# Weight remainders of the second segment's projections: made by GpSimd instead of VectorE

### Which function is being tuned?

```python
h = rmsnorm(x, g_mix)
proj = h @ w_in                                  # 1024 x 3088: q|k|v, z, b, a, GLU
qkv = silu(causal_depthwise_conv(qkv_full, w_short))
g = -exp(a_log) * softplus(a_logit + dt_bias);  beta = sigmoid(b_logit)
o, s_new = gated_delta_rule(l2norm(q), l2norm(k), v, g, beta, s0)   # chunked, state decays by exp(g)
o = rmsnorm(o, g_o) * silu(z)
glu = glu_in[..., :CONV_CH] * sigmoid(glu_in[..., CONV_CH:])
cv = causal_depthwise_conv(conf_full, w_dw) + b_dw                  # 31 taps
cv = silu(group_layernorm(cv) * g_cln + b_cln)
x = x + concatenate([o, cv]) @ w_out
x = x + square(relu(rmsnorm(x, g_mlp) @ w_up)) @ w_down
x = x + (p_emb @ w_ple) * sigmoid(rmsnorm(x, g_ple) @ w_ple_gate)
y = rmsnorm(x, g_final)
```

### What was edited?

For the 25 projections of segment 1 the subtraction leaves VectorE's queue and stands in GpSimd's, at the same slot, ahead of that slot's decays and other work of that engine. It has a semaphore of its own, which TensorE waits for in place of VectorE's; VectorE's count is lowered by 25 for the jobs behind. `vector_load` no longer counts these subtractions, so the places of the convolution's taps are computed anew.

```diff
     def vector_load(h):
 
-        work = sum(job.kts / 4 for job in JOBS if 2 * job.j - 2 == h)
+        work = sum(job.kts / 4 for job in JOBS if 2 * job.j - 2 == h and not (job.s and job.kind in ("ab", "qkv", "gb", "ga", "z")))
...
+        w_lop = sem("w_lo_done_by_pool")
...
+        POOLED = [job.j for job in JOBS if job.kind in ("ab", "qkv", "gb", "ga", "z") and job.s]
+
+        def remainder_made(job):
+            if job.j in POOLED:
+                return w_lop, job.j - POOLED[0] + 1
+            return w_lod, job.j + 1 - (len(POOLED) if job.j > POOLED[-1] else 0)
...
         def _(pool):
...
+            def split_lo(job):
+                pool.wait_ge(w_hid, job.j + 1)
+                nc.gpsimd.tensor_tensor(w_lo[job.slot][:, 0:job.kts, 0:job.m], w_raw[job.slot][:, 0:job.kts, 0:job.m],
+                                        w_hi[job.slot][:, 0:job.kts, 0:job.m].bitcast(F32), ALU.subtract).then_inc(w_lop, 1)
+
             stages = {"dk": logits, "sc": key_norms, "lp": clear_blocks, "c1": decay, "sp": sample}
             for h in range(SLOTS):
+                if h % 2 == 0 and h // 2 + 1 in POOLED:
+                    split_lo(JOBS[h // 2 + 1])
                 for stage in SIDE[h]:
...
             def multiply(job, c, half=None):
...
                     if n == max(first, remainder):
-                        pe.wait_ge(w_lod, job.j + 1)
+                        pe.wait_ge(*remainder_made(job))
...
         def _(dve):
...
-                if h % 2 == 0 and h // 2 + 1 < len(JOBS):
+                if h % 2 == 0 and h // 2 + 1 < len(JOBS) and h // 2 + 1 not in POOLED:
                     split_lo(JOBS[h // 2 + 1])
```

### What did one profiled run look like?

One profiled execution on the slowest core, in us unless ns is written; L12 is line 12 of the kernel. 1 busy time (PEld: TensorE's weight loads), 2 busy tenths in 40 slices (PEclk: granted clock), 3 DMA queues, 4 the chain that ended last, 5 costly groups with the idle time before them and its releaser, 6 DMA issues.

```text
span 1560.2 us, 28024 instructions
## 1 busy us (share of the span) xinstructions
PE 1464.5 (94%) x11722; PEld 1278.0 (82%) x11722; DVE 985.0 (63%) x1713; ACT 702.2 (45%) x1089; POOL 65.1 (4%) x84
## 2 busy tenths in 40 slices
PE   5999988999999989999999999999999999999997
PEld 3787777889877767777777767789999999999986
DVE  4766998897665667789866546565433434344553
ACT  6655535545645224344232444565423324234554
POOL 0000100001000030010001000000000000000000
PEclk9999999999999989999999999999999999999999
DMA  7355434332225144332323124334233333233222
GB/s 224 95 142 141 109 116 134 98 98 84 55 85 110 50 108 121 92 100 86 105 72 86 42 79 124 108 96 136 82 93 84 93 84 94 83 91 89 83 85 78
DMA packets 282514, 153.46 MB, mean 98 GB/s; under 512 B 37428, under 2 KB 273132, under 8 KB 282381
## 3 DMA queue, kind: packets, MB, share of 16 engines
q1 hardware_dynamic: 282245, 151.15, 34.4%
q10 hardware_dynamic: 144, 0.52, 0.1%
HBM read 135.06 MB, written 17.00 MB: 97 GB/s over the span
## 4 chain that ended last, share of the span: by engine, by line
PE 65%; DVE 18%; ACT 8%; issue 4%; DMA 3%; SPq 1%; POOL 1%; DVEq 0%; ACTq 0%
PE ps L1390 57%; DVE of L2101 4%; DVE w_lo L1738 2%; PE ps L1537 1%; DVE Xp L2016 1%; DVE yb L1821 1%; DVE prod L2015 1%; ACT L1015 1%; PE ps L1561 1%; DMA Lp<-lt_dram 1%; DVE yb L1767 1%; ACT w_hi L1011 1%; DVE xT L1776 1%; DVE u_lo L1853 0%; DMA xin<-in_x_prompt 0%
## 5 line engine op out<-in xcount | busy, mean ns | idle before, releaser
L1011 ACT ACTIVATE w_hi<-w_raw 128x1024 fp32r<-128x1024 f32 (+3 forms) x258 | 231.8, 901 | 219.4 <-DMA w_raw<-in_w_down 112.8
L1738 DVE TENSOR_TENSOR w_lo<-w_raw,w_hi 128x1024 fp32r<-128x1024 f32 (+3 forms) x258 | 266.2, 1032 | 52.0 <-ACT w_hi L1011 50.9
L1390 PE MATMUL ps<-hh_hi,w_hi 128*128 128x256 f32 (+1 forms) x960 | 181.3, 331 | 8.0 <-DVE yb L1790 3.5
L1390 PE MATMUL ps<-hh_lo,w_hi 128*128 128x256 f32 (+1 forms) x960 | 178.4, 326 | 0.0
L2101 DVE SCALAR_TENSOR_TENSOR of<-gl,wdw,of 128x512 f32<-128x512 f32 x240 | 176.0, 777 | 1.0
L1390 PE MATMUL ps<-hh_hi,w_lo 128*128 128x256 f32 (+1 forms) x960 | 174.0, 323 | 0.0
L1390 PEld LDWEIGHTS ps<-hh_hi,w_hi 128*128 128x128 f32 x960 | 146.6, 191 | 28.9 <-issue 10.6
L1776 DVE TENSOR_TENSOR xT<-xT,ps 128x512 f32<-128x512 f32 (+2 forms) x152 | 84.0, 552 | 128.8 <-PE ps L1390 128.4
L1390 PE MATMUL ps<-u_hi,w_hi 128*128 128x512 f32 (+2 forms) x768 | 152.8, 335 | 8.9 <-ACT w_hi L1011 4.1
L1390 PEld LDWEIGHTS ps<-hh_lo,w_hi 128*128 128x128 f32 x960 | 145.5, 190 | 14.7 <-issue 1.3
L1390 PEld LDWEIGHTS ps<-hh_hi,w_lo 128*128 128x128 f32 x960 | 145.2, 188 | 14.1 <-issue 1.0
(11 more groups left out here) (287 smaller groups left out, 1795.4 us busy)
## 6 DMA issues: line engine op xcount, KB each, us to landing
w_raw<-in_w_up SPq DMA_DIRECT2D x64, 512.0 KB, 4.2
w_raw<-in_w_in SPq DMA_DIRECT2D x48, 512.0 KB, 4.3
w_raw<-in_w_down SPq DMA_DIRECT2D x64, 256.0 KB, 2.8
w_raw<-in_w_down SPq DMA_DIRECT2D x32, 512.0 KB, 3.8
w_raw<-in_w_out SPq DMA_DIRECT2D x16, 512.0 KB, 3.8
w_raw<-in_w_ple_gate SPq DMA_DIRECT2D x16, 512.0 KB, 3.8
qt<-qkv_dram SPq DMA_DIRECT2D x8, 768.0 KB, 5.6
xin<-in_x_prompt SPq DMA_DIRECT2D x8, 512.0 KB, 6.4
```

Source lines behind the costliest of these rows:

```text
L1011: nc.scalar.activation(w_hi[job.slot][:, 0:job.kts, 0:job.m], w_raw[job.slot][:, 0:job.kts, 0:job.m], ACT.Copy).then_inc(w_hid, 1)
L1390: last = nc.tensor.matmul(dst, weights[w][:, k, 0:m], rows[:, lo:hi], start=n == 0, stop=n == size - 1)
L1738: nc.vector.tensor_tensor(w_lo[job.slot][:, 0:job.kts, 0:job.m], w_raw[job.slot][:, 0:job.kts, 0:job.m], w_hi[job.slot][:, 0:job.kts, 0:jo ...
```

### What were the times without the change?

| | before |
|---|---|
| median of 3 runs | 1563.42 us (1561.71 to 1565.67) |
| the profiled execution | 1562.01 us, span 1560.2 us |
| PE (TensorE) busy | 1464.5 us, 94% |
| DVE (VectorE) busy | 985.0 us, 63% |
| ACT (ScalarE) busy | 702.2 us, 45% |
| POOL (GpSimd) busy | 65.1 us, 4% |

### Faster or slower?

Change in run time: +1.3%.

With the change the kernel takes 1583.09 us (median of 4 executions, 1577.67 to 1588.13) against 1563.03 us before (median of 4, the three of the table above among them): a ratio of 1.0129, 95% interval 1.0107 to 1.0151. It is 20 us slower, where 9.5 us less had been forecast.

A forecast was written before the change was run, and what follows sets the result against it. VectorE was taken as the limit for a good part of 180 to 370 us, mainly 180 to 270. 8 + 2 - 0.5 = 9.5 us off 1563.4 gave 1554 us, between 1544 and 1564.

The forecast's parts named there:

- the work only moves: Second segment's projections: about 29.5 us of remainders leave VectorE, GpSimd gets some 50 us more, being busy 2 us in 30.
- 0.5 us for later decays: Deduction from the gain for decays coming later on GpSimd: 0.5 us.
- strongest way to the other side: GpSimd's 2.1 us operations slow VectorE's by half of their 50 us, or delay decays: loss some 5 us, 1568 us; slower 0.10.
- freeing VectorE of 29.5 us brings 10 us: Second segment's projections: 8 us from 180 to 270 us after taps refill, plus 2 us from 300 to 370 us.
- 6.1 us of waits for remainders: TensorE's matmuls waited 6.1 us for remainders in the kernel before; this should mostly go.
- the stretch at 370 us: The change was taken to act where the second segment's projections run, roughly 180 to 370 us into the span.
- the taps refill a quarter of the room: Convolution taps, levelled over VectorE's load, refill a quarter of the 11 us gained from about 9 remainders; 8 us remain.
- the clock could be counted as nothing: TensorE's granted clock falls to 0.89 and 0.90 from 180 to 270 us; any clock coming back counted as nothing.
- GpSimd keeps up: A projection occupies TensorE some 7 us and remainders are queued a projection ahead, so GpSimd delivers them in time.
- an estimate of 2.1 us: GpSimd's time for one 128x1024 remainder, continued in a straight line from 0.89 us (128x256) and 1.28 us (128x512).

### Why was the prediction wrong?

The main cause of the 20 us: GpSimd's subtraction reads SBUF for 2.39 us, and VectorE's instructions with two tensors from SBUF that meet it stand still meanwhile. The 25 subtractions lengthened them by 30.7 us (VectorE busy 985.8 us, and 955.1 us with the same tap places and no remainders made at all), so the 29.5 us that left VectorE all came back; between those two kernels lie 21 us of time by their ratios to the kernel before, 23.8 us by their medians, which are of different rounds. Of the whole, GpSimd's subtractions with the convolution's taps left in their places lost 11.7 us, and the new places of the taps by themselves 7.1 us. With memsets in place of the subtractions, as long on GpSimd but reading nothing, the kernel took 1561.4 us, so it is the reading, and neither the queue nor GpSimd's load.

Point by point:

- **That the work only moves.** The forecast let GpSimd's operations run beside VectorE's and charged 0.5 us for later decays. This is the step that failed. The decays were indeed no loss (917 ns each in the mean against 890, and no wait of TensorE or VectorE in the stage is put down to one), but a tap under a subtraction took up to 2.94 us instead of 0.75, and an instruction of the inverse 2.58 us instead of 0.42. The forecast did name this as its strongest way to the other side, with half of 50 us and 1568 us, and gave slower 0.10; the lengthening was 30.7 us, and the loss four times the 5 us. Its 5 us also had no working: half of 50 us gives back 25 of the 29.5 us, which by itself leaves VectorE no fuller than before. The trace of the kernel before already held a sign: taps beside GpSimd's decays took up to 1.15 us instead of 0.75, under operations of about 1 us; subtractions of 2.4 us could have been priced from them.
- **That freeing VectorE of 29.5 us brings 10 us.** Also wrong, and apart from the first. With the remainders left out and the taps where they had been, the kernel took 1556.8 us, 3.4 us less than before (0.9957 to 0.9992). VectorE was 95% busy there, but taking 29.5 us from it did not shorten the stage by 10. TensorE's 6.1 us of waits for remainders did go, yet TensorE ran on and stopped at evictions and taps (2.61, 2.20 us), and the 4.8 us wait at an eviction was not VectorE's at all: with the stores of finished projections put earlier in the DMA queue, and VectorE's work unchanged, it fell to 1.6 us and the kernel took 1550.8 us, though its profiled execution shows the gain mostly as shorter busy time of TensorE at a higher granted clock (0.99 instead of 0.97 up to the output projection). The forecast also ended the stretch at 370 us, while the first matmul of the output projection comes at 429.8 us.
- **That the taps refill a quarter of the room.** Mis-sized. The load estimate that lost the subtractions moved 10 taps behind 183 us (94 to 104). With that alone, the subtractions still on VectorE, the kernel took 1567.3 us, 7.1 us more; with nobody making remainders these tap places used up the whole gain (1559.3 us, 0.9976 to 1.0008).
- **That the clock could be counted as nothing.** It went against the change. TensorE's longest waits became longer (5.26 and 6.53 us, where 4.83 us was the longest before), and from 240 to 250 us its granted clock was 0.50, that is 1.2 GHz. In the stage from 183 us to the output projection it was busy 10.3 us longer with the same matmuls and idle 16.6 us longer. How much of the 20 us the clock alone makes was not separated.
- **That GpSimd keeps up.** Right. The subtraction took 2.39 us against an estimate of 2.1 us, and no wait of TensorE in the stage is put down to a remainder in the changed kernel.

The stage from 183 us to the output projection became 26.9 us longer, and 6.9 us of that are made up afterwards. Most of this is TensorE's busy time: from the output projection to the end of the span it was busy 1075.6 us in the changed kernel and 1080.9 before, with the same matmuls, at a mean granted clock of 0.99 against 0.98; it idled 1.6 us less. Why the clock was higher there is open.

### What carries over to other kernels?

Work given to GpSimd was free to VectorE here only where VectorE did not read two tensors from SBUF meanwhile, or where GpSimd only wrote: before moving work, look up which operands VectorE's instructions of that stretch have, and price the move by how long GpSimd reads (60.6 us of subtractions, 30.7 us of lengthening), not only by what leaves VectorE. A full engine beside an idling one is no proof of the limit: leave the work out altogether and measure before planning who else could do it (here 3.4 us). And when a schedule levels load by an estimate, a change of that estimate is a second change, to be timed by itself.

### What was not expected?

- Eight subtractions of 128x128 cost less than one of 128x1024 (1573.6 against 1583.1 us), although GpSimd works longer on them (0.60 us each in the mean): each cost an instruction of the inverse on VectorE 0.14 us, a third of the 0.46 us that a piece lasts by itself. The Trainium skill says on the page "SBUF — State Buffer", section "SBUF: two separate sides", that the shared pair of ports is held for the whole instruction; in these rows VectorE loses less than the trace shows as the instruction's duration. Whether the hold is that short, or runs partly beside a fixed part of VectorE's instruction (one of 128x31 still takes 0.19 us in the changed kernel), was not separated.
- The order of two stores and a load in the queue of DMA issues was worth 11.4 us (1562.23 to 1550.80 us), more than the 3.4 us that leaving out all of VectorE's remainders in that stage was worth, and its profiled execution shows it mostly as a higher granted clock and not as shorter waits.
